# A two-layer decoder trunk: the first chunk's opening moved among the z tiles, and four changes of order

**Profiler page.** The page is one execution under the profiler, slowest core; times in us unless marked ns, Lnnn a source line. Parts: engine busy times, 40 slices in busy tenths (PEclk is TensorE's granted clock), DMA queues, the critical chain, the costliest instruction groups (busy, mean ns, idle before and its releaser), DMA issues.

```text
span 1523.9 us, 29062 instructions
## 1 busy us (share of the span) xinstructions
PE 1471.8 (97%) x11768; PEld 1377.7 (90%) x11768; DVE 756.7 (50%) x1282; ACT 594.8 (39%) x908; POOL 163.1 (11%) x194
## 2 busy tenths in 40 slices
PE   7999988889999999999999999998999999999998
PEld 6999988787999999999999867655799999999998
DVE  6787465767964444443232336465444444443222
ACT  5444432334334434432222454366434433432111
POOL 1000022220810000000010001452030000000000
PEclk9999989999999999999999999799999999999999
DMA  5222200003363233233332321365322233232332
GB/s 214 83 88 86 76 1 29 28 29 138 113 200 97 83 96 91 88 93 105 90 93 84 99 84 56 108 188 155 111 107 84 83 96 96 83 96 86 92 89 80
DMA packets 47999, 144.64 MB, mean 95 GB/s; under 512 B 6848, under 2 KB 16160, under 8 KB 46768
## 3 DMA queue, kind: packets, MB, share of 16 engines
q1 hardware_dynamic: 41472, 118.57, 25.0%
q0 software_dynamic: 6160, 20.79, 4.4%
q10 hardware_dynamic: 288, 4.19, 0.7%
HBM read 134.73 MB, written 7.76 MB: 94 GB/s over the span
## 4 chain that ended last, share of the span: by engine, by line
PE 87%; DVE 7%; issue 3%; ACT 2%; DVEq 0%; DMA 0%; ACTq 0%; POOLq 0%
PE PS L559 85%; DVE arena L1809 2%; PE PS L1076 1%; DVE arena L1955 1%; ACT wsplit L1256 0%; DVE arena L1799 0%; DVE arena L1804 0%; DVE wsplit L1711 0%; DVE arena L1997 0%; ACT arena L1605 0%; DMA gains<-in_gains 0%; DVE arena L1807 0%; DVE arena L1978 0%; ACT arena L1427 0%; DVEq L1807 0%
## 5 line engine op out<-in xcount | busy, mean ns | idle before, releaser
L559 PE MATMUL PS<-xnh,wsplit 128*128 128x260 f32 x3904 | 637.9, 284 | 15.2 <-DVE wsplit L1711 12.7
L559 PEld LDWEIGHTS PS<-xnh,wsplit 128*128 128x128 f32 x3904 | 540.7, 189 | 18.1 <-DVE wsplit L1711 13.1
L559 PE MATMUL PS<-xnl,wsplit 128*128 128x260 f32 x1952 | 394.5, 284 | 0.0
L1256 ACT ACTIVATE wsplit<-wring 128x1024 fp32r<-128x1024 f32 x176 | 182.9, 1040 | 442.9 <-PE PS L559 439.5
L1711 DVE TENSOR_TENSOR wsplit<-wring,wsplit 128x1024 fp32r<-128x1024 f32 x176 | 210.8, 1199 | 211.2 <-ACT wsplit L1256 211.1
L559 PEld LDWEIGHTS PS<-xnl,wsplit 128*128 128x128 f32 x1952 | 302.1, 189 | 0.0
L559 PE MATMUL PS<-hidh,wsplit 128*128 128x260 f32 x1408 | 226.6, 283 | 0.0
L559 PEld LDWEIGHTS PS<-hidh,wsplit 128*128 128x128 f32 x1408 | 192.9, 188 | 0.0
L559 PE MATMUL PS<-arena 128*128 128x128 f32 (+9 forms) x1104 | 172.5, 324 | 13.3 <-DVE arena L1955 7.5
L559 PEld LDWEIGHTS PS<-arena 128*128 128x128 f32 (+2 forms) x1104 | 134.1, 191 | 48.3 <-issue 30.2
L559 PE MATMUL PS<-hidl,wsplit 128*128 128x260 f32 x704 | 141.3, 282 | 0.0
(11 more groups left out here) (403 smaller groups left out, 1672.1 us busy)
## 6 DMA issues: line engine op xcount, KB each, us to landing
wring<-in_w_gu SPq DMA_DIRECT2D x88, 512.0 KB, 3.6
wring<-in_w_dn SPq DMA_DIRECT2D x32, 512.0 KB, 3.5
wring<-in_w_proj SPq DMA_DIRECT2D x28, 512.0 KB, 3.6
wring<-in_w_dn SPq DMA_DIRECT2D x16, 384.0 KB, 3.1
wring<-in_w_outa SPq DMA_DIRECT2D x8, 512.0 KB, 4.1
wring<-in_w_inc SPq DMA_DIRECT2D x8, 512.0 KB, 3.6
wring<-in_w_uq SPq DMA_DIRECT2D x8, 512.0 KB, 4.5
wring<-in_w_outc SPq DMA_DIRECT2D x8, 512.0 KB, 4.4
```

Source lines behind the costliest of these rows:

```text
L559: return pe.matmul(out, lhsT, rhs, start=start, stop=stop)
L1256: act.activation(dst[:, 0:w], wring[slot(stage, u)][:, 0:w], ACT.Copy).then_inc(s('w_hi'), 1)
```

**Timings so far.**

- median of three: 1524.06 us (1522.6 to 1528.78)
- profiled execution, its own time: 1525.59 us
- its span: 1523.9 us
- mean granted clock of TensorE: 0.983
- PE busy: 1471.8 us, 97%
- DVE busy: 756.7 us, 50%
- ACT busy: 594.8 us, 39%
- GpSimd busy: 163.1 us, 11%
- chain of waits that ended last: PE 87%, DVE 7%, issue 3%, ACT 2%

**Reference program.**

```python
def gated_delta_chunked(q, k, v, g, beta, S0, chunk):
    def step(S, inp):                       # one chunk, heads batched
        cum = jnp.cumsum(gi, axis=-1)
        decay = jnp.exp(jnp.where(incl, cum[..., :, None] - cum[..., None, :], -jnp.inf))
        kb = ki * bi[..., None]
        lower = jnp.where(strict, jnp.einsum('bhid,bhjd->bhij', kb, ki) * decay, 0.0)
        rhs = jnp.concatenate([vi * bi[..., None], kb * jnp.exp(cum)[..., None]], axis=-1)
        sol = lax.linalg.triangular_solve(eye + lower, rhs, ...)
        u, w = sol[..., :dv], sol[..., dv:]
        v_new = u - w @ S
        attn = jnp.einsum('bhid,bhjd->bhij', qi, ki) * decay
        o = (qi * jnp.exp(cum)[..., None]) @ S + attn @ v_new
        S = S * jnp.exp(last)[..., None] + jnp.einsum(..., ki * jnp.exp(last - cum)[..., None], v_new)

def hybrid_layer(x, ...):                   # layer 0
    proj = rms_norm(x, norm_g) @ w_in       # q k v, z, gates, SSD's z, x B C, dt
    ...  # causal conv, silu, l2 norms, gated DeltaNet and SSD recurrences
    o = rms_norm(o, gdn_norm) * jax.nn.silu(g_z)
    y = rms_norm((y + ssm_D * xs) * jax.nn.silu(s_z), ssm_norm)
    return x + jnp.concatenate([o, y], -1) @ w_out

def mla_layer(x, pos, past, ...):           # layer 1
    cq, ckv, kr = jnp.split(rms_norm(x, norm_g) @ w_in, [Q_LORA, Q_LORA + KV_LORA], axis=-1)
    ...  # up-projections, per-head norms, rope, 16 heads of causal attention; sample rows read a paged cache
    return x + y, rows

def swiglu_ffn(x, norm_g, w_gate_up, w_down):   # after each of the two
    gate, up = jnp.split(rms_norm(x, norm_g) @ w_gate_up, 2, axis=-1)
    return x + (jax.nn.silu(gate) * up) @ w_down
```

**Patch.** The first chunk's four DeltaNet decays, beta rows and key products, which stood after z tile 7, are issued after z tile 5, in other PSUM banks and with results in buffers that the first chunk uses only later; DVE, ACT and GpSimd do their part of it at the same place. The sample tokens' tables are made after tile 5 and spread over the partitions by TensorE after tile 6. ACT applies Silu to seven z tiles before it waits for the eighth. At the beginning of the head loop two score products of head 1 are issued ahead of the wait for the sample queries' inputs. In ACT's turns of the head loop the copy of a pair's output comes first. The first two latent weight blocks are split one before and one after the last tile of the down projection of layer 0, where both were split ahead of that tile. The output is stored tile by tile. Context and repeated definitions are left out of the diff.

```diff
@@ -237,8 +239,9 @@
-        at[0] = 0
-        tabs = take(2, 512)
+        tabs = scoret
+        arg0, bm0, dect0, lt0 = ecum[:, 1], ecum[:, 2], vb, kdec
+        kdarg0 = work[:, 8192:8196]
@@ -445,11 +448,10 @@
                     pages()
-            for k in range(0, KD, 2):
-                for p in range(2):
-                    sp_.wait_ge(tile_taken[p], TBASE['dn1'] + k // 2 + 1)
-                sp_.dma_start(O['y'][:, k:k + 2], xres[:, k:k + 2, :]).then_inc(s('big_stored'), 16)
-            sp_.wait_ge(s('big_stored'), 32 + 16 * (KD // 2))
+            for k in range(KD):
+                sp_.wait_ge(tile_taken[k % 2], TBASE['dn1'] + k // 2 + 1)
+                sp_.dma_start(O['y'][:, k:k + 1], xres[:, k:k + 1, :]).then_inc(s('big_stored'), 16)
+            sp_.wait_ge(s('big_stored'), 32 + 16 * KD)
@@ -484,7 +486,7 @@
                 for l in range(LV + 1):
-                    pool.tensor_tensor(by(mt[:, l], GH), by(lt, GH), across(const(f'inv{l}'), GH), ALU.mult)\
+                    pool.tensor_tensor(by(mt[:, l], GH), by(lt if c else lt0, GH), across(const(f'inv{l}'), GH), ALU.mult)\
@@ -665,25 +667,46 @@
                     length(2 * z - 1)
+                if z == 5:
+                    first_front()
+                if z == 6:
+                    sample_spread()
+            def first_front():
+                pe.wait_ge(s('cumt_ready'), 1)
+                pe.wait_ge(s('l2_done'), 8)
+                pe.wait_ge(s('ln_ready'), R_L2 + 8)
+                for h in range(GH):
+                    ins = mm(PS[:, 6, h * 128:(h + 1) * 128], la[:, 0, h:h + 1].broadcast_to([128, 128]), const('triu'))
+                ins.then_inc(s('cumB_mm'), 1)
+                for h in range(GH):
+                    ins = mm(PS[:, 5, h * 128:(h + 1) * 128], beta[:, 0, h:h + 1].broadcast_to([128, 128]), ident)
+                ins.then_inc(s('betaB_mm'), 1)
+                key_key(0)
+            def key_key(c):
+                for h in range(GH):
+                    k_ = hid[:, TK + h, c * 128:(c + 1) * 128]
+                    ins = mm(PS[:, 4, h * 128:(h + 1) * 128], k_, k_)
+                ins.then_inc(s('kk_mm'), 1)
+            def sample_spread():
+                pe.wait_ge(s('sprep_ready'), 1)
+                mm(PS[:, 7, 0:192], const('ones')[0:8, :], valx[0:8].rearrange("p a b -> p (a b)"))
+                for m in range(4):
+                    for e in range(2):
+                        at_ = 192 + (m * 2 + e) * NS
+                        mm(PS[:, 7, at_:at_ + NS], tabs[0:8, e, m * 128:(m + 1) * 128], ident[0:8, 0:8])
+                mm(PS[:, 7, 256:288], const('ones'), qkp.rearrange("p a b -> p (a b)"))
+                mm(PS[:, 7, 288:304], const('ones'), bcp.rearrange("p a b -> p (a b)")).then_inc(s('spread_mm'), 1)
...
-            pe.wait_ge(s('cumt_ready'), 1)
-            pe.wait_ge(s('l2_done'), 8)
             pe.wait_ge(s('silu_done'), NCONV)
-            for p in range(2):
-                pe.wait_ge(tile_taken[p], 14)
-            pe.wait_ge(s('ln_ready'), R_L2 + 8)
-            pe.wait_ge(s('sprep_ready'), 1)
-            mm(PS[:, 7, 0:192], const('ones')[0:8, :], valx[0:8].rearrange("p a b -> p (a b)"))
-            for m in range(4):
-                for e in range(2):
-                    at_ = 192 + (m * 2 + e) * NS
-                    mm(PS[:, 7, at_:at_ + NS], tabs[0:8, e, m * 128:(m + 1) * 128], ident[0:8, 0:8])
-            mm(PS[:, 7, 256:288], const('ones'), qkp.rearrange("p a b -> p (a b)"))
-            mm(PS[:, 7, 288:304], const('ones'), bcp.rearrange("p a b -> p (a b)")).then_inc(s('spread_mm'), 1)
@@ -740,25 +756,27 @@
                     pe.wait_ge(s('ln_ready'), R_MIX + c - 1)
-                decays(range(GH))
-                if c:
+                    decays(range(GH))
                     pe.wait_ge(s('w_ready'), c)
-                for h in range(GH):
-                    ins = mm(PS[:, 3, h * 128:(h + 1) * 128], beta[:, c, h:h + 1].broadcast_to([128, 128]), ident)
-                ins.then_inc(s('betaB_mm'), 1)
-                if c == 0:
-                    key_key(0)
-                else:
+                    for h in range(GH):
+                        ins = mm(PS[:, 3, h * 128:(h + 1) * 128], beta[:, c, h:h + 1].broadcast_to([128, 128]), ident)
+                    ins.then_inc(s('betaB_mm'), 1)
...
                     pe.wait_ge(s('ot_taken'), c)
-                decays(range(GH, NDEC))
-                if c == 0:
+                    decays(range(GH, NDEC))
+                    pe.wait_ge(s('vnew_ready'), c)
+                else:
+                    pe.wait_ge(s('bm_ready'), 1)
                     key_query(0)
-                else:
-                    pe.wait_ge(s('vnew_ready'), c)
+                    pe.wait_ge(s('arg_ready'), 1)
+                    pe.wait_ge(s('ecum_ready'), 1)
...
                 ins.then_inc(s('ktm_mm'), 1)
+                if c == 0:
+                    for p in range(2):
+                        pe.wait_ge(tile_taken[p], 14)
+                    decays(range(GH, NDEC))
@@ -1102,11 +1120,13 @@
+                score_part(1, 0)
+                score_part(1, 1)
...
                 for m in range(MH // 2):
-                    if m % 2 == 0:
-                        score_part(1, m // 2)
+                    if m in (2, 4):
+                        score_part(1, m // 2 + 1)
@@ -1308,14 +1328,15 @@
                         high(dn, (e + 2) // 4, (e + 2) % 4)
+                    elif part == 1 and l == 0:
+                        high('inc', 0, 0)
                     if part == 2 and l == 0:
-                        if tile == KD - 1:
-                            for u in range(2):
-                                high('inc', 0, u)
...
                         square(2, tile, taken)
+                        if tile == KD - 1:
+                            high('inc', 0, 1)
@@ -1375,6 +1396,19 @@
                 p = z % 2
+                if z == 6:
+                    act.wait_ge(s('arg_ready'), 1)
+                    act.activation(dect0, arg0, ACT.Exp).then_inc(s('dect_ready'), 1)
+                    act.activation(ecum[:, 0], PS[:, 6, :], ACT.Exp).then_inc(s('ecum_ready'), 1)
+                if z == 7:
+                    act.wait_ge(s('spread_mm'), 1)
+                    act.activation(ab, PS[:, 7, 0:NDEC * NS].rearrange("p (a b) -> p a b", b=NS), ACT.Exp)
+                    apx_ps = PS[:, 7, 192:256].rearrange("p (m e b) -> p m e b", e=2, b=NS)
+                    act.activation(apx[:, :, 0, :], apx_ps[:, :, 0, :], ACT.Exp)
+                    act.activation(apx[:, :, 1, :], apx_ps[:, :, 1, :], ACT.Copy).then_inc(s('spread_ready'), 1)
+                    for q in range(2):
+                        act.wait_ge(tile_taken[q], 13 + (q == 0))
+                    act.activation(hid[:, TZ:TZ + 7, :], hid[:, TZ:TZ + 7, :], ACT.Silu)
@@ -1391,7 +1425,7 @@
                 act.wait_ge(tile_taken[p], 14)
-            act.activation(hid[:, TZ:TZ + 8, :], hid[:, TZ:TZ + 8, :], ACT.Silu).then_inc(s('silu_done'), 1)
+            act.activation(hid[:, TZ + 7, :], hid[:, TZ + 7, :], ACT.Silu).then_inc(s('silu_done'), 1)
@@ -1411,18 +1445,12 @@
             for c in range(NCH):
-                act.wait_ge(s('arg_ready'), 2 * c + 1)
-                act.activation(dect[:, 0], arg[:, 0], ACT.Exp).then_inc(s('dect_ready'), 1)
-                if c == 0:
-                    act.wait_ge(s('spread_mm'), 1)
-                    act.activation(ab, PS[:, 7, 0:NDEC * NS].rearrange("p (a b) -> p a b", b=NS), ACT.Exp)
-                    apx_ps = PS[:, 7, 192:256].rearrange("p (m e b) -> p m e b", e=2, b=NS)
-                    act.activation(apx[:, :, 0, :], apx_ps[:, :, 0, :], ACT.Exp)
-                    act.activation(apx[:, :, 1, :], apx_ps[:, :, 1, :], ACT.Copy).then_inc(s('spread_ready'), 1)
                 if c:
+                    act.wait_ge(s('arg_ready'), 2 * c + 1)
+                    act.activation(dect[:, 0], arg[:, 0], ACT.Exp).then_inc(s('dect_ready'), 1)
...
                     act.wait_ge(s('h_ready'), c)
-                act.activation(ecum[:, 0], PS[:, 0, :], ACT.Exp).then_inc(s('ecum_ready'), 1)
+                    act.activation(ecum[:, 0], PS[:, 0, :], ACT.Exp).then_inc(s('ecum_ready'), 1)
@@ -1622,12 +1650,12 @@
                 n = i - 1
+                if i >= 3 and i % 2:
+                    pair_out((i - 3) // 2)
...
                     probs_out(i - 1)
-                if i >= 3 and i % 2:
-                    pair_out((i - 3) // 2)
@@ -1750,16 +1778,16 @@
                         dve.wait_ge(gemm_ready[p], TBASE[dn] + tile // 2 + 1)
-                        if l == 0 and tile == KD - 1:
-                            for u in range(2):
-                                low('inc', 0, u)
...
                         low(dn, (e + 2) // 4, (e + 2) % 4)
+                    elif part == 1 and l == 0:
+                        low('inc', 0, 0)
...
                     gained_low(2, KD - 1)
```

(61 more changed lines are left out.)

**Estimate beforehand.** PE was taken to bound the kernel, with time to come only from its pauses and the slower clock around them. The terms 3 + 4.2 + 2.6 + 1.5 + 0.7 made 12 us, so 1512 us, range 1506 to 1519.

**Effect.** Change in run time: -1.1%.

The changed kernel takes 1508.06 us (median of 4, 1504.23 to 1510.99) against 1523.33 us (median of 4): 15.3 us less by the medians, and a ratio over all executions of 0.9893 with a 95% interval of 0.9869 to 0.9916, which is 16.3 us. The time lies inside the range, 4 us under the figure.

The account below looks back on a forecast made before the run.

Parts of the forecast that it names:

- Loop's beginning: Head loop's beginning: two score products fill the 1.39 us pause; some 5 us of clock counted at a quarter; together 2.6 us.
- Opening: Last z tile to first inversion level: 8 us moves into the projection, costing 4.5 to 5.5 there; net 3 us less.
- Latent weights: Latent tiles: splitting the first block earlier saves 2.3 us of pause and 1.9 of slow start; together 4.2 us.
- ACT's turns: Head loop's second part: copying first ends most of PE's 2.6 us wait, other waits take some back; 1.5 us.
- Last store: End of the kernel: the smaller last store is worth about 0.7 us.
- Other side: Projection: inserted work pauses PE twice for 5 us, opening gives nothing back; kernel near 1532 us; chance of slower 0.02.

**Why the prediction was right, and where its sizes were off.**

The forecast was 1512 us in a range of 1506 to 1519, down from 1524; the kernel took 1508.06 us. Main cause, shown: PE, the matrix engine, runs at full clock through stretches where it ran at half. The same 11768 instructions kept it busy for 1457.7 us after 1471.8, 14.1 of the 20.2 us between the two profiled executions; shorter pauses made 6.1. Of the 14.1, the beginning of the head loop has 6.2 (13.8 us busy became 7.6). The Trainium skill, "TensorE: Matmul & The Clock Gate", section "What's actually happening", says that recent activity of the engine sets which of two clocks passes, 1.2 or 2.4 GHz. The trace agrees: products of one shape took 1.80 us at the low level and 1.10 at the high one.

Below, "by the ratio" is the gain from the ratio to the kernel before, with its 95% interval.

- **Loop's beginning, the step that missed.** The forecast gave 2.6 us: 1.4 for the pause, and "if the filled pause keeps it up, some 5 us more go, which I count at a quarter". The mechanism was right, and so was the size of the two parts, 6.4 us together; the quarter was too low. In five traces that have the pause, PE's granted clock from the products just ahead of it to the first sample product of the head loop was 0.58 to 0.65; in the three where it was filled it was 1.00, 1.00 and 0.82. The changed kernel's trace gained 7.3 us there. With the two score products' move alone the kernel took 1518.84 us against 1523.97, by the ratio 5.5 us (3.2 to 7.8); with everything else changed and only this put back it took 1515.63 against 1508.06. The proof that it is the clock: with 1.25 us of products done a second time in that pause, and nothing moved, the kernel took 1519.38 us, still 4 us less (ratio 0.9974, 0.9961 to 0.9988).
- **Opening.** Work of the first chunk's opening was moved into the projection. Forecast 3 us net, "not 8": a chain of about 10 us stays, and the insert costs 4.5 to 5.5. Measured 9.6 us for the chain, 5.5 for the insert and 3.3 net at the first inversion product, so each term held in this pair of traces. There is a spread: PE's restart behind the wait for DVE's arguments stood at 204.2 us in all three traces with the new opening, and at 205.9 to 207.8 in the five with the old one. By the next FFN 1.4 us of the gain of 3.3 were left, with the inversion at a clock of 0.71. DVE's arguments now stop PE for 3.32 us at once (2.25 before), a term the forecast left out; but that the longer wait costs clock isn't shown, as the clock was low behind it in two of three traces and behind the shorter one in three of five. Alone, the opening brought 2.3 us by the ratio (0.8 to 3.7; 1521.03 against 1523.97).
- **Latent weights.** The first two weight blocks of the latent tiles are split earlier. Forecast 4.2 us, 2.3 of pause and 1.9 of slow start. The two traces give 4.4; alone it took 1518.02 us against 1523.97, by the ratio 5.3 us (3.2 to 7.5). Both halves showed: pause from 2.57 us to none, four products from 1.07 to 0.64 us.
- **ACT's turns.** ACT copies a pair's output first. Forecast 1.5 us, from shorter waits in the head loop. PE's pauses there fell from 7.2 to 5.7 us, which is that figure. But alone the kernel took 1519.56 us against 1524.14, by the ratio 3.8 us (2.0 to 5.6). In its trace 3.2 us more went behind the loop, from the last copy of turned probabilities to the next FFN's norm (25.2 us became 22.0); the forecast had no term for it. That it comes from the turns isn't shown: two of five traces without the change were as short.
- **Last store.** Forecast 0.7 us. From issue to end of span 3.1 us became 2.4.
- **Other side.** The insert was said to be able to stall PE in the projection for 5 us twice. It didn't: PE was busy all 17.10 us at full clock.

The parts add up. By their ratios the four measured alone give 5.5 + 5.3 + 2.3 + 3.8 = 16.9 us, and the store 0.7 by the traces; the whole change gives 16.3 (interval 12.8 to 20.0). The forecast of 12 us was short mainly at the loop's beginning (5.5 us alone for 2.6) and at ACT's turns (3.8 alone for 1.5).

What stays open: two of the four executions of the changed kernel took 6 us more than the other two, at a mean clock of 0.989 instead of 0.993. There is no trace of them, so where their clock fell isn't known.

**What to carry to other kernels.**

Read the granted clock of every stretch behind a pause of a busy TensorE, and price a pause by both: here a pause of 1.4 us was worth 5.5 us by the kernel's time (7.3 in the profiled pair), one of 2.6 us 5.3 (4.4 in the pair). Fill such a pause with products that have to be made anyway; even useless ones paid. Where work is moved out of a serial opening, look at what is left: the chain that remains (here 9.6 us) and the price of the insert (5.5 us) took most of the 18.4 us back.

**What was not expected of the hardware.**

- The low clock needn't begin at the pause. With the score products back behind the wait, the instructions after the pause of 1.39 us ran at full rate for 2 us (eight of 16 columns in 0.96 us) and then at half (1.73 us), with PE never idle between.
- It also fell without a pause: with the score products alone moved, sixteen instructions of 16 columns took 2.46 us where the fully changed kernel took 1.86, and no pause in the 30 us before them was over 0.31 us. From 965 to 1025 us that execution ran at a clock of 0.89.
- The same program differs between executions. Behind the same wait of 3.32 us four instructions took 1.19 us in one kernel and 0.68 in another that is the same up to that point; behind the wait of 2.25 to 2.50 us of the old opening they took 1.19 us in three traces and 0.68 in two. The Trainium skill, "TensorE: Matmul & The Clock Gate", section "What's actually happening", calls the gate's window "free-running". That would fit this spread; no run here shows the window itself. Executions of the kernel with the pause filled by repeated products ranged from 1515.4 to 1523.2 us with mean clocks from 0.991 down to 0.984. Gains of this kind need several executions, as one trace shows one draw.
